# Six products instead of eight in each round of a schedule, over eight rounds instead of six

### What does this kernel compute?

```python
prev = jnp.concatenate([shift_prev, p_rw[:, :-1]], axis=1)
xs = p_rw + (prev - p_rw) * lp['mu']
r, wd, kr, vr, ad, gd = split_cols(xs, RW_SIZES)
w_log = -jax.nn.softplus(-(lp['w0'] + jnp.tanh(wd) @ lp['w2'])) - 0.5
decay = jnp.exp(-jnp.exp(w_log.astype(jnp.float32)))
a = jax.nn.sigmoid(lp['a0'] + ad @ lp['a2'])
kk = heads(kr * lp['k_k'])
kk = kk / jnp.maximum(jnp.sqrt(jnp.sum(kk * kk, -1, keepdims=True)), 1e-12)
kr = kr * (1.0 + (a - 1.0) * lp['k_a'])
o, wkv_last = wkv7_scan(rh, heads(decay), kh, vh, -kk, kk * ah, wkv0.astype(jnp.float32))
bonus = jnp.sum(rh * kh * lp['r_k'].astype(jnp.float32), -1, keepdims=True) * vh
```

### Which lines change?

The 48 products of a unit (32 in group 0) are cut into pieces of six a round, from round 0 of the unit on; a piece can hold the end of one tile and the start of the next. With them the steps that use the products move, as the table `STEP` says: what needs k comes one round later, what needs v or r two rounds later, and P has eleven steps instead of nine. `V_AT`, the round in which V begins, goes from 10 to 11. The groups begin at rounds 0, 70, 144 and 214 instead of 0, 69, 142 and 211, and the norms after the last group one round later still. The narrow r of group 1 stands whole in the round of its last piece. No arithmetic changes. The diff, without three hunks (GpSimd's calls, which take their step numbers from `STEP`, and one in VectorE's):

```diff
@@ -81,9 +81,13 @@
 MASKED = -1e28
 
 SPR = 8
-V_AT = 10
+V_AT = 11
 V_N = 7
-BASE = [0, 69, 142, 211]
+BASE = [0, 70, 144, 214]
+
+
+STEP = {"k": 3, "sq": 4, "pn": 5, "v": 6, "kk": 6, "bv": 6, "bk": 7, "r": 8, "rk": 9, "end": 9, "bn": 10}
+PER_ROUND = 6
 
 
 class Signals:
@@ -169,7 +173,7 @@
         return BASE[2] + {"H0": -1, "H1": 32, "S": 40}[q]
     if gi == 2:
         return BASE[3] + (8 * q if q else 2)
-    return BASE[3] + (73 + 4 * q if q < 4 else 97 + 2 * (q - 4))
+    return BASE[3] + (74 + 4 * q if q < 4 else 98 + 2 * (q - 4))
 
 
 def lora_at(gi, t):
@@ -178,8 +182,8 @@
     if t == 0:
         return [b - 1, b - 1, b]
     if gi < NG - 1:
-        return [b + 54 + 8 * (t - 1), b + 55 + 8 * (t - 1), b + 56 + 8 * (t - 1)]
-    return [b + 62 + 2 * (t - 1), b + 63 + 2 * (t - 1), b + 64 + 2 * (t - 1)]
+        return [b + 55 + 8 * (t - 1), b + 56 + 8 * (t - 1), b + 57 + 8 * (t - 1)]
+    return [b + 64 + 2 * (t - 1), b + 65 + 2 * (t - 1), b + 66 + 2 * (t - 1)]
 
 
 def norm_rounds(gi):
@@ -202,14 +206,14 @@
         b = BASE[gi]
         for (n, j), at in norm_rounds(gi).items():
             put(L, at, ("L", gi, n, j))
-        first = b - 8 if gi == 0 else BASE[gi - 1] + 64
+        first = b - 8 if gi == 0 else BASE[gi - 1] + 65
         for i in range(4):
             put(T, first + i, ("T", gi, i, 0))
         for t in range(1 if gi == 0 else 3):
             for k, at in enumerate(lora_at(gi, t)):
                 put(X, at, ("X", gi, t, k))
         for ui, u in enumerate(units_of(gi)):
-            for k in range(SPR + 1):
+            for k in range(STEP["bn"] + 1):
                 put(P, b + SPR * ui + k, ("P", gi, u, k))
             for k in range(V_N):
                 put(V, b + SPR * ui + V_AT + k, ("V", gi, u, k))
@@ -229,14 +233,27 @@
 ROUNDS = rounds()
 
 
+def tiles_of(gi):
+    return "kv" if gi == 0 else "kvr"
+
+
+def pieces_of(gi, k):
+
+    out = []
+    for i, nm in enumerate(tiles_of(gi)):
+        a, b = max(0, PER_ROUND * k - 16 * i), min(16, PER_ROUND * (k + 1) - 16 * i)
+        if a < b:
+            out.append((nm, a, b))
+    return out
+
+
 def projections():
 
     out = []
     for now in ROUNDS:
         for th, gi, u, k in now:
-            if th == "P" and u != "S" and k in (2, 4, 6) and (k < 6 or gi >= 1):
-                nm = {2: "k", 4: "v", 6: "r"}[k]
-                out.append((gi, nm, u))
+            if th == "P" and u != "S":
+                out += [(gi, nm, u) for nm in tiles_of(gi) if k == STEP[nm]]
             elif th == "X" and k == 2:
                 out.append((gi, "lor%d" % u, -1))
     return out
@@ -718,21 +735,21 @@
                 r_ = mm(pb[:, kc * TS:(kc + 1) * TS], xnb[0][:TS, kc * 128:(kc + 1) * 128], identb[:TS, :TS], True, True)
             r_.then_inc(*s.inc("pe_done", ("hps",)))
 
-        def inproj(gi, nm, u, half):
+        def inproj(gi, nm, u, k0, k1):
             q = RW_AT[(gi, nm, u)]
             wt = wsl[q % NWB]
             narrow = is_narrow(gi, nm)
-            if narrow and half == 0:
+            if narrow and k1 < 16:
                 return
             key = ("ip", gi, nm, u)
             c0, n = (OUTW - 1, GT - OUTW + 1) if narrow else (0, GT)
-            if half == 0 or narrow:
+            if k0 == 0 or narrow:
                 pb, free = IP.take(key)
                 for w in s.need("pe", ("wrw", q), *hT_ready(gi), *free): pe.wait_ge(*w)
             pb = IP.at(key)
-            for kc in range(16) if narrow else range(8 * half, 8 * half + 8):
+            for kc in range(16) if narrow else range(k0, k1):
                 r_ = mm(pb[:, 0:n], wt[:, kc, :], hT[:, kc, c0:c0 + n], kc == 0, kc == 15)
-            if half == 1:
+            if k1 == 16:
                 r_.then_inc(*s.inc("pe_done", key, ("used", q)))
                 if gi == 1:
                     pb, free = PS.take(("sp",) + key)
@@ -743,26 +760,18 @@
 
         def prep(gi, u, k):
             K = (gi, u)
-            if k in (0, 1) and u != "S":
-                if k == 1:
-                    lora_w(gi, u)
-                inproj(gi, "k", u, k)
-            elif k == 1:
+            if k == 1:
                 lora_w(gi, u)
-            elif k in (2, 3):
-                if k == 2:
-                    lora_a(gi, u)
-                if u != "S":
-                    inproj(gi, "v", u, k - 2)
-            elif k in (4, 5):
-                if k == 4:
-                    n = 8 * TS if u == "S" else GT
-                    pn, free = PS.take(("pn",) + K)
-                    for w in s.need("pe", ("sq",) + K, *free): pe.wait_ge(*w)
-                    mm(pn[:, 0:n], bones, sq[:, 0:n], True, True).then_inc(*s.inc("pe_done", ("pn",) + K))
-                if u != "S" and gi >= 1:
-                    inproj(gi, "r", u, k - 4)
-            elif k == 8 and gi >= 1:
+            elif k == 2:
+                lora_a(gi, u)
+            elif k == STEP["pn"]:
+                n = 8 * TS if u == "S" else GT
+                pn, free = PS.take(("pn",) + K)
+                for w in s.need("pe", ("sq",) + K, *free): pe.wait_ge(*w)
+                mm(pn[:, 0:n], bones, sq[:, 0:n], True, True).then_inc(*s.inc("pe_done", ("pn",) + K))
+            for nm, k0, k1 in pieces_of(gi, k) if u != "S" else []:
+                inproj(gi, nm, u, k0, k1)
+            if k == STEP["bn"] and gi >= 1:
                 t0, n = (0, 8 * TS) if u == "S" else (64 * oc0(gi, u), GT - 64 * oc0(gi, u))
                 pbn, free = PS.take(("pbn",) + K)
                 for w in s.need("pe", ("rk",) + K, *free): pe.wait_ge(*w)
@@ -941,7 +950,7 @@
                 if th == "P":
                     prep(gi, u, k)
                 elif th == "X" and k < 2:
-                    inproj(gi, "lor%d" % u, -1, k)
+                    inproj(gi, "lor%d" % u, -1, 8 * k, 8 * k + 8)
                 elif th == "V":
                     solve(gi, u, k)
                 elif th == "R":
...
@@ -1206,25 +1213,25 @@
                 else:
                     r_ = act.activation(av[:], pa[:, 0:GT], AF.Sigmoid, bias=vec[:, V_A0 + u:V_A0 + u + 1])
                 r_.then_inc(*s.inc("act_done", ("av",) + K, ("rd", ("pa",) + K)))
-            elif k == 3:
+            for nm in tiles_of(gi) if not S_ else "":
+                if k == STEP[nm]:
+                    shifted(gi, nm, u)
+            if k == 3:
                 for w in s.need("act", ("cum",) + K, *([("AR0",) + p_, ("PC",) + p_, ("AR1",) + p_, ("BK1",) + p_] if p_ else []), *([("pbn",) + p_] if p_ and p_[0] >= 1 else [])): act.wait_ge(*w)
                 act.activation(Pt[:, :, 1:C + 1], v3(cum[:, 0:n], C), AF.Exp, scale=-C0).then_inc(*s.inc("act_done", ("Pt",) + K))
                 act.activation(iP[:, 0:n], cum[:, 0:n], AF.Exp, scale=C0).then_inc(*s.inc("act_done", ("iP",) + K))
+            elif k == STEP["sq"]:
                 for w in s.need("act", ("kkx" if S_ else "xk",) + K): act.wait_ge(*w)
                 if S_:
                     r_ = act.activation(sq[:, 0:n], bv[:, 0:n], AF.Square)
                 else:
                     r_ = act.activation(sq[:], xk[:], AF.Square, scale=vec[:, V_KK + u:V_KK + u + 1])
                 r_.then_inc(*s.inc("act_done", ("sq",) + K))
-            elif k == 4:
-                if not S_:
-                    shifted(gi, "v", u)
+            elif k == STEP["pn"]:
                 for w in s.need("act", ("pn",) + K): act.wait_ge(*w)
                 act.activation(sq[:, 0:n], PS.at(("pn",) + K)[:, 0:n], AF.Ln, bias=1e-18, scale=1.0).then_inc(*s.inc("act_done", ("lnn",) + K, ("rd", ("pn",) + K)))
                 for w in s.need("act", ("lnn",) + K): act.wait_ge(*w)
                 act.activation(sq[:, 0:n], sq[:, 0:n], AF.Exp, scale=-0.5).then_inc(*s.inc("act_done", ("rn",) + K))
-            elif k == 6 and gi >= 1 and not S_:
-                shifted(gi, "r", u)
 
         def solve(gi, u, k):
             K = (gi, u)
@@ -1587,18 +1594,15 @@
                 if S_:
                     for w in s.need("dve", ("BK0",) + p_): dve.wait_ge(*w)
                     dve.tensor_tensor(c3(bv[:, 0:n], 8), c3(xk_, 8), b3(vec[:, V_KK:V_KK + 8], TS), ALU.mult).then_inc(*s.inc("dve_done", ("kkx",) + K))
-                else:
-                    mixed(gi, "k", u, xk, xs_["k"][:, u * TS:(u + 1) * TS], *([("AR1",) + p_, ("um",) + p_] if p_ else []))
-                    s.stamp("dve_done", ("xk",) + K)
-            elif k == 4:
+            if k == STEP["k"] and not S_:
+                mixed(gi, "k", u, xk, xs_["k"][:, u * TS:(u + 1) * TS], *([("AR1",) + p_, ("um",) + p_] if p_ else []))
+                s.stamp("dve_done", ("xk",) + K)
+            if k == 4:
                 col = 8 if S_ else u
                 before = [("S32", gi - 1, u // 4, NCH - 1)] if gi and not S_ else []
                 for w in s.need("dve", ("Pt",) + K, *before): dve.wait_ge(*w)
                 dve.tensor_copy(PC[:, :, col:col + 1], Pt[:, :, C:C + 1]).then_inc(*s.inc("dve_done", ("PC",) + K))
-                if not S_:
```

(26 more changed lines are left out.)

### What did one profiled run look like?

One profiled execution on the slowest core, in us unless ns is written; L12 is line 12 of the kernel. 1 busy time (PEld: TensorE's weight loads), 2 busy tenths in 40 slices (PEclk: granted clock), 3 DMA queues, 4 the chain that ended last, 5 costly groups with the idle time before them and its releaser, 6 DMA issues.

```text
span 2663.7 us, 59906 instructions; the slowest of 8 cores (2650.5 to 2663.7 us)
## 1 busy us (share of the span) xinstructions
PE 2173.2 (82%) x23193; PEld 1303.5 (49%) x23352; DVE 1379.5 (52%) x2904; ACT 1073.9 (40%) x2108; POOL 632.3 (24%) x711
## 2 busy tenths in 40 slices
PE   1777766767878787876877794999999999999994
PEld 0345443444445444443433342566666666666662
DVE  2546354545466465643454336666651146666457
ACT  2666445554555456541344312433330023333124
POOL 0334132323334233321333245300001100000100
PEclk9978778778889799967888697999999999999997
DMA  5432333333333223251100143344435554443644
GB/s 120 88 73 42 73 65 77 53 81 57 74 72 66 41 50 54 45 104 51 29 1 3 20 74 69 58 77 74 72 52 77 81 86 73 76 74 55 118 77 142
DMA packets 62135, 177.92 MB, mean 67 GB/s; under 512 B 11968, under 2 KB 20832, under 8 KB 58880
## 3 DMA queue, kind: packets, MB, share of 16 engines
q0 software_dynamic: 41088, 139.15, 31.1%
q1 hardware_dynamic: 20768, 34.93, 4.0%
HBM read 300.40 MB, written 12.79 MB: 118 GB/s over the span
## 4 chain that ended last, share of the span: by engine, by line
PE 67%; DVE 11%; ACT 9%; issue 8%; POOL 3%; DMA 1%; DVEq 0%; ACTq 0%; SPq 0%; POOLq 0%
PE pIPa L695 12%; PE pIPb L695 11%; PE pVB L695 10%; PE pPS L695 8%; PE pVA L695 6%; PE pVC L695 6%; PE pR L695 5%; PE pVB L696 3%; PE pVA L696 2%; PE pR L696 2%; ACT P L1338 2%; PE pVC L696 1%; DVE WT L1651 1%; DMA S_s<-swkv_in 1%; DVE mn L1776 1%
## 5 line engine op out<-in xcount | busy, mean ns | idle before, releaser
L695 PE MATMUL pIPa<-hT,wsl 128*128 128x512 bf16 (+1 forms) x737 | 191.2, 410 | 12.7 <-issue 9.3
L695 PE MATMUL pVB<-h1T,wsl 128*128 128x354 bf16 (+1 forms) x1056 | 166.5, 315 | 33.4 <-ACT h1T L1398 33.4
L695 PE MATMUL pIPb<-hT,wsl 128*128 128x512 bf16 (+1 forms) x699 | 176.0, 399 | 11.9 <-issue 9.6
L2007 POOL DMA_DIRECT2D wsl<-w_up x88 | 46.8, 534 | 504.8 <-PE pVB L695 122.1
L1651 DVE TENSOR_TENSOR WT<-pVB,WT 128x512 bf16<-128x512 f32 (+1 forms) x131 | 89.3, 682 | 130.6 <-PE pVB L696 114.2
L695 PEld LDWEIGHTS pVB<-h1T,wsl 128*128 128x128 bf16 x1056 | 102.8, 97 | 92.3 <-issue 34.2
L696 PE MATMUL pVB<-WT,Lk 64*64 64x128 bf16 (+2 forms) x3152 | 116.0, 219 | 34.3 <-DVE WT L1651 29.2
L695 PEld LDWEIGHTS pIPa<-hT,wsl 128*128 128x128 bf16 x800 | 77.4, 110 | 114.6 <-issue 64.8
L1993 POOL DMA_DIRECT2D wsl<-w_rw x98 | 58.1, 593 | 306.0 <-PE pVA L696 186.8
L1236 ACT CAST Lk<-pVA 128x512 bf16<-128x512 f32 (+1 forms) x164 | 94.6, 577 | 81.4 <-PE pVA L696 80.9
L2073 POOL TENSOR_TENSOR S_p<-St,PC 128x256 f32<-128x256 f32 x64 | 53.2, 831 | 289.0 <-DVE St L1682 287.8
(11 more groups left out here) (583 smaller groups left out, 5325.5 us busy)
## 6 DMA issues: line engine op xcount, KB each, us to landing
wsl<-w_rw POOLq DMA_DIRECT2D x98, 512.0 KB, 5.2
wsl<-w_up POOLq DMA_DIRECT2D x88, 512.0 KB, 5.1
wsl<-w_dn POOLq DMA_DIRECT2D x64, 352.0 KB, 5.7
xt<-xseq SPq DMA_DIRECT2D x16, 1024.0 KB, 6.2
wsl<-w_out POOLq DMA_DIRECT2D x16, 512.0 KB, 5.2
wab<-w_att POOLq DMA_DIRECT2D x5, 1024.0 KB, 25.5
h1T<-w_dn POOLq DMA_DIRECT2D x12, 352.0 KB, 17.7
y_main<-RB SPq DMA_DIRECT2D x8, 352.0 KB, 2.4
```

The lines of the kernel that those rows point to most:

```text
L695: return pe.matmul(out, lhsT, rhs, start=start, stop=stop)
L2007: pool.dma_start(out=wsl[slot][:], in_=w_up[x[1]]).then_inc(*s.inc("w_slot%d" % slot, ("ld",) + x, by=16))
```

### What were the times without the change?

| | before |
|---|---|
| time, median of 3 (lowest to highest) | 2666.79 us (2663.63 to 2882.65) |
| profiled execution, its own time | 2665.57 us |
| its span, slowest core | 2663.7 us |
| spans of the cores | 2650.5 to 2663.7 us |
| TensorE busy | 2173.2 us, 82% |
| VectorE busy | 1379.5 us, 52% |
| ScalarE busy | 1073.9 us, 40% |
| GpSimd busy | 632.3 us, 24% |
| chain that ended last | TensorE 67%, VectorE 11%, ScalarE 9%, issue 8% |

### Did it help?

New time over old: 0.9775, so faster.

The kernel took 2605.77 us after the change, beside 2666.3 us before; the ratio is 0.9775, with a 95% interval of 0.9761 to 0.9789, so it became 2.1 to 2.4% faster.

What follows compares the result with a forecast made beforehand. It took the in-order queues, with TensorE waiting for uncovered ScalarE and VectorE hops, as the bound. Gains of 42 and 13 us, less 12 and 8, made about 35 us net: 2632 us, range 2592 to 2674.

Steps and rivals of the forecast that it cites:

- What bounds the stage: Groups 1 and 3: nothing saturated, TensorE busy 44.71 of 67 and 52.73 of 66 us, waiting for ScalarE and VectorE hops.
- 42 us from groups 2 and 3: Groups 2 and 3, 16 units: 2.6 us saved in each by covering two idle stretches and moving the square.
- filling empty rounds: Two rounds without products per unit get six each: 1.3 us saved in the first, 0.7 in the second at half effect.
- setting the square a round later: Before pn in groups 2 and 3: ScalarE's square comes a round after Pt and iP, saving 0.6 us a unit.
- 13 us from groups 0 and 1: Groups 0 and 1, which lack the full r: 0.8 us saved in each of 16 units.
- 12 us for four more rounds: Cost of the added rounds, each a mostly uncovered hop chain of about 3 us.
- 8 us for work that is only displaced: Cost of about 8 us for work that the change moves elsewhere rather than covers.
- Nothing for the clock: Fewer idle stretches may keep the clock up, but 0 us counted, as group 3 has 0.92 already.
- The way to the other side: Groups 1 to 3: pbn before the next iP stalls ScalarE 1.5 us in 24 units; about 2710 us; slower had chance 0.07.
- Its 35 us: Whole kernel: net time saved, the gains in all groups less the added rounds and displaced work.

### Why was the prediction right in direction and range, and left out the main cause?

**Main cause.** The kernel became 61 us shorter, and 53.4 us of it stand in the second of its four groups, which went from 321.2 to 267.8 us. There TensorE waits far less for VectorE to read one PSUM bank. Only in this group each weight tile also meets the 32 columns of the short sequences, in 16 "short products" that use one bank in turn with the low-rank and norm products. Before, the low-rank product `pa` took the bank right behind the short products of tile k, and their reader stood in VectorE's queue behind about 4 us of other work: 29.3 us of wait in eight units. Waits for the other short products, most of them those of v ahead of the norm product `pn`, came to 22.6 us. After the change all these waits come to 6.5 us.

The experiments bear this out from both sides. In the old kernel, with k's short products behind `pa` and the first half of v's products, and ScalarE's read of k behind that of `pa`, the time was 2627.75 us; with those of v and r moved too it was 2623.39 us, and the group 42.8 us shorter. With VectorE's scan and reads at the head of their round and the bank's order as it was, the time was 2639 us, and `pa`'s wait 7.3 us. With the bad order back in the new kernel and 2.6 us of extra scans ahead of the read, the wait was 28.5 us and the time 2634.0 us. The order alone, without the queue, cost nothing that can be told (2606.7 against 2605.8 us). Some 11 of the 53.4 us are not shown to come from the bank; the new kernel with eight products a round instead of six is 5.9 us longer in this group, so a part of them may come from spreading.

The other three groups together changed by 1.7 us, because two larger terms cancel there. Against the old kernel, the new one with eight products a round is 8.6, 17.5 and 15.9 us longer in them: that is what the later steps cost, 42.0 us. Six products a round instead of eight then bring 7.1, 14.7 and 21.9 us, 43.7 us.

Point by point, of the prediction:

- *What bounds the stage: no engine is full, TensorE waits for hops over ScalarE and VectorE.* Right. But it was read from a unit of group 3, and the time was in group 1, whose 44.7 busy of 67 us at a clock of 0.71 the prediction quoted and did not ask about. The waits for the shared bank are a term that it left out, and the largest.
- *42 us from groups 2 and 3: 2.0 us a unit, 32 us in all, by filling empty rounds, and 0.6 us a unit, 10 us, by setting the square a round later.* About right as a gain: spreading brought 36.6 us there, and in six units of group 2 `pn`'s wait for the square went from 4.5 to 0.4 us.
- *13 us from groups 0 and 1.* Spreading brought 7.1 and 5.9 us, 13.0 us. But these two groups became 51.9 us shorter together, most of it by the bank.
- *Against it 12 us for four more rounds and 8 us for work that is only displaced.* This is the step that failed: the later steps made groups 0, 2 and 3 together 42.0 us longer. How much of that the added rounds are was not tried apart. So groups 2 and 3 gained 3.2 us, where at least 22 (42 less all of the 20) were expected.
- *Nothing for the clock.* Too low. In group 1 the granted clock rose from 0.77 to 0.83, and TensorE's busy time fell by 14.6 us with the same work.
- *The way to the other side: pbn's product one round before the next unit's iP stalls ScalarE, about 2710 us.* It did not come so (and its own terms, 36 and 12 us, add up to 2715). What pbn's later place did bring is a small wait in the same bank: `pa` or `pw` of the next unit waited for the reader of pbn, 19.5 us in 22 places over the whole kernel, at most 1.8 us each.

The prediction gave 0.64 to a change within 2% and 0.29 to one faster by more, which came. Its 35 us and the measured 61 us lie in one range because two errors offset each other in part: the later steps were counted as 10 us net (20 less the square's 10) and cost 42.0, and the bank's 47.5 us in group 1 were not counted at all. That the range of 2592 to 2674 us held the measured 2606 us was luck.

The Trainium skill, "PSUM — Partial Sum Buffer", section "PSUM bank collisions raise a hardware error", has it that two engines must not be on the same bank and the same 32 partitions at once, at whatever address. By that rule, unused columns of another busy bank would not have freed the short products of waiting: they would have waited for that bank's readers. No run here shows such a collision; the runs show only the waits that keep the engines apart.

### What carries over to other kernels?

Where several producers use one PSUM bank in turn, look at each hand-over: TensorE, going through its rounds in order, waited for the reader of the use before, and for all that stood ahead of that reader in its queue (29.3 us here). Put the use whose reader is late last, or the read early in its round; the first brought 36 us here with a few moved calls, the second 25 us with one line. When a schedule is spread, price the later steps by themselves, since they took back 42 of the 50 us that the spreading gave. And before summing a change over like stages, list the waits of the stage that is slowest for its work.

### What did the runs show that was not expected?

- What a shorter wait of TensorE gave back was idle time for one half only, the other half came by the clock: with VectorE's scan and reads moved ahead in the old kernel, six units of group 1 had 13.7 us less idle time and 13.9 us less busy time, as the granted clock rose from 0.77 to 0.85; and right behind a wait of 4.58 us seven products took 2.91 us instead of 1.90.
- The same order of the bank cost about 36 us in one schedule and nothing measurable in another, one round apart. An order that looks harmless in one layout can be the costliest thing in the next.
- The granted clock also fell while TensorE was not idle: from 1.00 to 0.70 and 0.50 within 6.5 us in which it was busy with small matmuls for 6.3 us, and the seven large products behind them took 3.17 us, where seven took 1.67 us elsewhere.
